# Even and odd heads taken together in two attention stages of a two-block transformer

## The diff under test

Layers a and b get an attention function of their own on TensorE, VectorE and ScalarE that goes through the units in pairs, an even head and the odd head of the same kind. The scores of the two heads are issued segment by segment in turn, and so are the weighted sums, chunk by chunk. Step j now has the scores of pair j, the transposes of pair j - 2 and the weighted sums of pair j - 3. Places for the probabilities and their transposes grow to four each, in parts of `work`; the gated output gets two halves of one part. VectorE takes one reciprocal for two units, and one maximum instruction over both segments of a unit.

```diff
+        def prob_slot(i):
+            return work[:, 0, :] if i % 4 == 3 else prob[:, i % 4, :]
+        def prob_t_slot(u):
+            return (prob_t[:, 0, :], prob_t[:, 1, :], work[:, 1, :], work[:, 3, :])[u % 4]
+        def gated_half(p):
+            return work[:, 2, p % 2 * TOK:(p % 2 + 1) * TOK]
+        def mixed_home(p):
+            return bank[(1, 2)[p % 2]][:, 0:TOK]
 # ScalarE
+            def attention_by_two(st):
+                for j in range(n // 2 + 6):
+                    for i in (2 * j, 2 * j + 1):
+                        s = bank[S_BANK[st][i % 4]]
+                        if i >= 4:
+                            act.wait_ge(*reached(st, "prob_turned", i - 3))
+                        act.wait_ge(*reached(st, "negmax", i + 1))
...
+                    for u in (2 * j - 4, 2 * j - 3):
+                        act.wait_ge(*reached(st, "prob_turned", u + 1))
+                        if u >= 4:
+                            act.wait_ge(*reached(st, "mixed", u - 3))
+                        nc.scalar.activation(prob_t_slot(u), bank[T_BANK[st][u % 2]][:], ACT.Copy).then_inc(stage_sem["prob_t"], 1)
...
 # VectorE
+                        nc.vector.tensor_reduce(negmax[:, i % 4, 0:len(segs)], s[:].rearrange("p (g n) -> p g n", g=len(segs)), AX.X, ALU.max,
+                                                negate=True).then_inc(stage_sem["negmax"], 1)
+                    if 0 < j <= n // 2:
+                        u = 2 * (j - 1)
+                        dve.wait_ge(*reached(st, "exp", u + 2))
+                        then(nc.vector.reciprocal(inv[:, two, 0:len(segs)], total[:, two, 0:len(segs)]), "inv")
...
 # TensorE
+            def attention_by_two(st):
+                for j in range(n // 2 + 4):
+                    if j < n // 2:
+                        if j >= 2:
+                            pe.wait_ge(*reached(st, "exp", 2 * j - 2))
+                        for g in range(len(plan[2 * j][1])):
+                            for i in (2 * j, 2 * j + 1):
+                                last = nc.tensor.matmul(bank[S_BANK[st][i % 4]][:, c0:c0 + nk], query_operand(st, h, q0),
+                                                        key_operand(st, h, k0, nk), start=True, stop=True)
...
+                    for u in (2 * j - 4, 2 * j - 3):
+                        pe.wait_ge(*reached(st, "prob", u + 1))
+                        if u >= 2:
+                            pe.wait_ge(*reached(st, "prob_t", u - 1))
+                        for k in range(4):
+                            last = nc.tensor.transpose(bank[T_BANK[st][u % 2]][:, k * P:(k + 1) * P], prob_slot(u)[:, k * P:(k + 1) * P], eye)
...
+                    v = 2 * j - 6
+                        pe.wait_ge(*reached(st, "prob_t", v + 2))
+                        for t, chunk, c, first, end in pieces:
+                            for u in (v, v + 1):
+                                par = u % 2 * HD
+                                last = nc.tensor.matmul(b[par:par + HD, t * P:(t + 1) * P], value_operand(st, plan[u][0], chunk),
+                                                        prob_t_slot(u)[:, c:c + P], start=first, stop=end)
...
-            attention("a")
+            attention_by_two("a")
...
-            attention("b")
+            attention_by_two("b")
```

More of the change, by code:

```diff
@@ L728, in linear @@
                         after(pos)
+            def attention_by_two(st):
+                plan = plans[st]
+                ends, n = group_ends(st), len(plan)
+                for j in range(n // 2 + 6):
+                    for i in (2 * j, 2 * j + 1):
+                        if i >= n:
+                            continue
+                        s = bank[S_BANK[st][i % 4]]
+                        if i >= 4:
+                            act.wait_ge(*reached(st, "prob_turned", i - 3))
+                        act.wait_ge(*reached(st, "negmax", i + 1))
+                        for g, (t, q0, k0, nk, c0) in enumerate(plan[i][1]):
+                            last = nc.scalar.activation(prob_slot(i)[:, c0:c0 + nk], s[:, c0:c0 + nk], ACT.Exp,
+                                                        bias=negmax[:, i % 4, g:g + 1], accum_out=total[:, i % 4, g:g + 1])
+                        last.then_inc(stage_sem["exp"], 1)
+                    for u in (2 * j - 4, 2 * j - 3):
+                        if not 0 <= u < n:
+                            continue
+                        act.wait_ge(*reached(st, "prob_turned", u + 1))
+                        if u >= 4:
+                            act.wait_ge(*reached(st, "mixed", u - 3))
+                        nc.scalar.activation(prob_t_slot(u), bank[T_BANK[st][u % 2]][:], ACT.Copy).then_inc(stage_sem["prob_t"], 1)
+                    u = 2 * (j - 5) + 1
+                    if u in ends:
+                        p = ends[u]
+                        act.wait_ge(*reached(st, "gated", p + 1))
+                        nc.scalar.activation(attended(0, st, p), gated_half(p), ACT.Copy).then_inc(stage_sem["out_hi"], 1)
             def attention(st, evac=None, split_limit=NS):
@@ L1096, in add_gates, with attention_by_two @@
                     nc.vector.tensor_tensor(g, bank[4 + n % 4][:], g, ALU.add).then_inc(sem("gate_ready"), 1)
+            def attention_by_two(st, gate, read_before):
+                plan = plans[st]
+                ends, n = group_ends(st), len(plan)
+                wait_used(dve, read_before)
+                for j in range(n // 2 + 7):
+                    for i in (2 * j, 2 * j + 1):
+                        if i >= n:
+                            continue
+                        h, segs, _ = plan[i]
+                        s = bank[S_BANK[st][i % 4]]
+                        dve.wait_ge(*reached(st, "scores", i + 1))
+                        if st == "b":
+                            dve.wait_ge(sem("b_bias_ready"), h + 1)
+                            ins = nc.vector.tensor_tensor(s[:, 0:TOK], s[:, 0:TOK], near_bias(h)[:, segs[0][0], :], ALU.add)
+                            ins.then_inc(sem("b_bias_used"), 1)
+                            dve.wait_ge(sem("b_bias_used"), i + 1)
+                        if i >= 4:
+                            dve.wait_ge(*reached(st, "exp", i - 3))
+                        nc.vector.tensor_reduce(negmax[:, i % 4, 0:len(segs)], s[:].rearrange("p (g n) -> p g n", g=len(segs)), AX.X, ALU.max,
+                                                negate=True).then_inc(stage_sem["negmax"], 1)
+                    if 0 < j <= n // 2:
+                        u = 2 * (j - 1)
+                        segs = plan[u][1]
+                        two = slice(u % 4, u % 4 + 2)
+                        dve.wait_ge(*reached(st, "exp", u + 2))
+                        then(nc.vector.reciprocal(inv[:, two, 0:len(segs)], total[:, two, 0:len(segs)]), "inv")
+                        for i in (u, u + 1):
+                            for g, (t, q0, k0, nk, c0) in enumerate(segs):
+                                pr = prob_slot(i)[:, c0:c0 + nk]
+                                last = nc.vector.tensor_scalar(pr, pr, inv[:, i % 4, g:g + 1], None, ALU.mult)
+                            last.then_inc(stage_sem["prob"], 1)
+                    u = 2 * (j - 6) + 1
+                    if u in ends:
+                        p = ends[u]
+                        dve.wait_ge(*reached(st, "out_hi", p + 1))
+                        dve.wait_ge(*reached(st, "gated", p + 1))
+                        nc.vector.tensor_tensor(attended(1, st, p), gated_half(p), attended(0, st, p).bitcast(F32), ALU.subtract)\
+                          .then_inc(stage_sem["out_lo"], 1)
+                    u = 2 * (j - 4) + 1
+                    if u in ends:
+                        p = ends[u]
+                        dve.wait_ge(*reached(st, "mixed", u + 1))
+                        if p >= 2:
+                            dve.wait_ge(*reached(st, "out_hi", p - 1))
+                            dve.wait_ge(*reached(st, "out_lo", p - 1))
+                        gate(p, mixed_home(p), gated_half(p)).then_inc(stage_sem["gated"], 1)
@@ L1280, in _ @@
             dve.wait_ge(emptied["act"], group_at["a_out"])
-            attention("a", gate_a, last_unit["a_in"])
+            attention_by_two("a", gate_a, last_unit["a_in"])
             gains(1)
@@ L1295, in _ @@
             dve.wait_ge(emptied["act"], emptied_by(group_at["b_in"] + 31)[1])
-            attention("b", gate_bx, last_unit["b_in"])
+            attention_by_two("b", gate_bx, last_unit["b_in"])
             add_gates(4, 6)
@@ L1685, in attended_form @@
                 return ("rows", t)
+            def attention_by_two(st):
+                plan = plans[st]
+                starts, n = group_starts(st), len(plan)
+                for j in range(n // 2 + 4):
[3 more added lines that the diff above has]
+                        for g in range(len(plan[2 * j][1])):
+                            for i in (2 * j, 2 * j + 1):
```

(26 more changed lines are left out.)

## The program it belongs to

```python
# layer a: 16 heads of 64, 4 key/value heads, 256 context keys + 256 own keys
s = jnp.einsum('bqkgd,bskd->bkgqs', qi, k_all).astype(jnp.float32) * ATTN_SCALE
p = jax.nn.softmax(s, axis=-1)
o = jnp.einsum('bkgqs,bskd->bqkgd', p, v_all)
yx = (o * jax.nn.silu(z)) @ w_out
# and the context's own queries, against the 256 context keys alone
sc = jnp.einsum('bqkgd,bskd->bkgqs', qc, kc).astype(jnp.float32) * ATTN_SCALE
oc = jnp.einsum('bkgqs,bskd->bqkgd', jax.nn.softmax(sc, axis=-1), vc)
# layer b: 16 heads, a window of 4 rows x 16 columns with a bias, and 256 context keys
s_nb = jnp.einsum('bqhd,bqkhd->bhqk', qr, kw) * ATTN_SCALE + bias
s_cx = jnp.einsum('bqhd,bshd->bhqs', qr, kc) * ATTN_SCALE
p = jax.nn.softmax(jnp.concatenate([s_nb, s_cx], axis=-1), axis=-1)
```

## Where the time went without the edit

| what | us |
|---|---|
| median of three runs | 2254.55 |
| the profiled execution's own time | 2253.31 |
| its span in the trace | 2251.5 |
| TensorE busy in the span | 2127.4 (94%) |
| VectorE busy | 1521.8 (68%) |
| ScalarE busy | 1256.6 (56%) |

### Its profile

The page is one execution under the profiler, slowest core; times in us unless marked ns, Lnnn a source line. Parts: engine busy times, 40 slices in busy tenths (PEclk is TensorE's granted clock), DMA queues, the critical chain, the costliest instruction groups (busy, mean ns, idle before and its releaser), DMA issues.

```text
span 2251.5 us, 28685 instructions
## 1 busy us (share of the span) xinstructions
PE 2127.4 (94%) x10833; PEld 1705.7 (76%) x10833; DVE 1521.8 (68%) x1591; ACT 1256.6 (56%) x1345; POOL 91.3 (4%) x83
## 2 busy tenths in 40 slices
PE   5989999899998988999986999999999999999997
PEld 3775567778567767998865788888888888888886
DVE  5673454522764645445456888988888889888885
ACT  5344452523544644344433677777777777777774
POOL 0110000000300004000002000000000000000000
PEclk9999999999999989999987999999999999999999
DMA  8335001443623523555434799999999999999993
GB/s 312 107 125 180 1 1 57 143 138 88 98 77 131 152 73 121 184 186 172 166 113 150 265 373 337 367 337 357 351 354 354 353 368 335 368 338 361 339 364 139
DMA packets 275586, 497.11 MB, mean 221 GB/s; under 512 B 25940, under 2 KB 52856, under 8 KB 275496
## 3 DMA queue, kind: packets, MB, share of 16 engines
q1 hardware_dynamic: 273104, 489.72, 63.3%
q0 software_dynamic: 944, 3.31, 0.4%
q10 hardware_dynamic: 1448, 2.86, 0.3%
HBM read 494.78 MB, written 1.07 MB: 220 GB/s over the span
## 4 chain that ended last, share of the span: by engine, by line
issue 47%; PE 43%; DVE 4%; ACT 3%; DMA 1%; POOL 1%; SPq 1%; DVEq 0%; POOLq 0%; ACTq 0%; PEldq 0%
PE bank L1585 10%; PE bank L1587 10%; PE bank L1586 9%; PE bank L1706 5%; PE bank L1736 5%; PE bank L1721 2%; ACT w_hi L653 1%; PE bank L1639 1%; DVE w_lo L993 1%; SPq L539 1%; DMA first_raw_q<-in_w_mod 1%; PE bank L1710 1%; ACT prob L688 0%; DVE h_lo L1064 0%; DVE negmax L1166 0%
## 5 line engine op out<-in xcount | busy, mean ns | idle before, releaser
L993 DVE TENSOR_TENSOR w_lo<-raw,w_hi 128x2048 fp32r<-128x2048 f32 x117 | 268.2, 2299 | 309.5 <-ACT w_hi L653 309.4
L1377 DVE TENSOR_TENSOR w_lo<-raw,w_hi 128x2048 fp32r<-128x2048 f32 x165 | 373.6, 2288 | 63.5 <-ACT w_hi L905 63.5
L1377 DVE TENSOR_TENSOR w_lo_x<-raw_x,w_hi_x 128x2048 fp32r<-128x2048 f32 x165 | 376.8, 2291 | 47.2 <-ACT w_hi_x L905 46.9
L905 ACT ACTIVATE w_hi_x<-raw_x 128x2048 fp32r<-128x2048 f32 x168 | 323.0, 1923 | 129.9 <-PE bank L1587 129.9
L905 ACT ACTIVATE w_hi<-raw 128x2048 fp32r<-128x2048 f32 x168 | 322.2, 1918 | 50.6 <-PE bank L1587 49.6
L653 ACT ACTIVATE w_hi<-raw 128x2048 fp32r<-128x2048 f32 x117 | 222.5, 1908 | 199.5 <-PE bank L1587 194.7
L1585 PE MATMUL bank<-h_hi,w_hi 128*128 128x256 f32 (+1 forms) x864 | 259.3, 300 | 5.2 <-DVE w_lo L993 2.8
L1587 PE MATMUL bank<-h_hi,w_lo 128*128 128x256 f32 (+1 forms) x864 | 257.1, 298 | 0.0
L1586 PE MATMUL bank<-h_lo,w_hi 128*128 128x256 f32 (+1 forms) x864 | 256.8, 297 | 0.0
L1585 PE MATMUL bank<-w_hi,xe_hi 128*128 128x512 f32 x612 | 246.1, 402 | 1.4 <-DVE xe_lo L1428 1.4
L1587 PE MATMUL bank<-w_hi,xe_lo 128*128 128x512 f32 x612 | 241.9, 395 | 0.0
(11 more groups left out here) (262 smaller groups left out, 3602.6 us busy)
## 6 DMA issues: line engine op xcount, KB each, us to landing
raw<-in_e_w SPq DMA_DIRECT2D x168, 1024.0 KB, 6.7
raw_x<-in_e_w SPq DMA_DIRECT2D x168, 1024.0 KB, 7.2
raw<-in_w SPq DMA_DIRECT2D x33, 1024.0 KB, 5.3
raw<-in_w_qkv SPq DMA_DIRECT2D x24, 1024.0 KB, 5.1
raw<-in_w_mod SPq DMA_DIRECT2D x19, 1024.0 KB, 5.4
raw<-in_b_w_in SPq DMA_DIRECT2D x16, 1024.0 KB, 5.5
raw<-in_a_w_in SPq DMA_DIRECT2D x9, 1024.0 KB, 5.2
raw<-in_w_o SPq DMA_DIRECT2D x8, 1024.0 KB, 5.0
```

The source lines that it names most:

```text
L905: nc.scalar.activation(ring6(w_hi, w_hi_x, n, 1)[:, 0, :], ring6(raw, raw_x, n, 1)[:, 0, :], ACT.Copy).then_inc(x_hi_ready, 1)
L993: nc.vector.tensor_tensor(w_lo[:, m % NSPLIT, :], raw_unit(m), w_hi[:, m % NSPLIT, :].bitcast(F32), ALU.subtract).then_inc(lo_ready, 1)
L1377: nc.vector.tensor_tensor(ring6(w_lo, w_lo_x, n, 1)[:, 0, :], ring6(raw, raw_x, n, 1)[:, 0, :], ring6(w_hi, w_hi_x, n, 1)[:, 0, :].bitcast ...
```

## On the chip

New time over old: 0.9711, so faster.

The changed kernel takes 2191.39 us (median of four runs, 2183.29 to 2192.88) where the kernel before, beside it, takes 2253.66 us. The ratio is 0.9711, with a 95% interval of 0.9691 to 0.973: 62 us less.

What follows compares the result with a forecast made beforehand. TensorE was taken to bound both attention stages, and VectorE and ScalarE after the overlap. Savings of 24 x 1.3 + 16 x 0.9 = 45 us less 6 us fill and drain gave 2254.5 - 39 = 2215 us, range 2198 to 2246 us.

Steps and rivals of the forecast that it cites:

- TensorE bounds both stages, and the halves overlap.: Attention stages a and b: TensorE busy 134.0 of 137 and 85.4 of 90 us; neighbouring matmuls on opposite halves may overlap.
- A pair costs TensorE 1.1 + 1.2 + 1.1 = 3.4 us.: Both stages: scores, transposes and weighted sums of two units cost TensorE about 3.4 us instead of 5.32 if halves overlap.
- With waits between them I take 4.1 us in a: Stage a: VectorE (3.1 us a pair) and ScalarE (about 2.9) then bound; 24 pairs go from some 5.4 to 4.1 us.
- 4.4 us in b, 16 x 0.9 = 14 us less 3 for the longer pipeline.: Stage b: with VectorE busy 3.8 us a pair, pairs go from 5.3 to 4.4 us; about 3 us more fill and drain.
- 6 us for a longer fill and drain, 3 in each stage.: Both stages: the pipeline by pairs costs about 3 us more to fill and drain in each, 6 us against the gain.

Runs made afterwards that it cites:

- the three experiments that keep the bias: The changed kernel with both units of a pair on the same half (2229.31 us), sums head by head (2195.76 us), or scores not neighbours (2224.16 us).

## Afterwards

### Why the prediction was wrong in size: right on the overlap, wrong on what then bounds stage a

The main cause of the 62 us: scores and weighted sums of an even and an odd head use opposite halves of TensorE's array and now run at the same time. A pair of units, one of an even head and one of the odd head beside it, takes 3.11 us of TensorE instead of 5.32 us. With both units of a pair put on the same half, in 32 of the 40 pairs and with waits and lookahead of the change kept, the pair takes 4.82 us and the kernel 2229.3 us instead of 2191.4. So 1.71 of the 2.21 us come from the halves and 0.50 from going by pairs. With only the scores parted by transposes, the pair takes 4.30 us and the kernel 2224.2 us.

- *TensorE bounds both stages, and the halves overlap.* Right for the kernel before, and right on the overlap. No row before the change showed such an overlap. After it, sixteen matmul records take the 1.02 us that eight took. The Trainium skill, "TensorEngine Tiling (Array Packing)", section Tiling Modes, says that tiles can execute in parallel; this case's trace agrees, for f32 operands, by these numbers.
- *A pair costs TensorE 1.1 + 1.2 + 1.1 = 3.4 us.* Nearly right: 1.06 + 1.02 + 1.02 = 3.11 us. Eight transposes in one run take 1.02 us, not twice the 0.6 of four. A pair turns three times between kinds of matmul where two units turned six times; with the overlap taken away, the pairing alone still saves 0.50 us a pair. The Trainium skill, "TensorEngine Tiling (Array Packing)", section Tiling Modes, says that changing the tiling mode drains TensorE; the 0.50 us fit that, and no run here tells the drain from the other parts of pairing.
- *"With waits between them I take 4.1 us in a".* This is the step that failed. It let VectorE and ScalarE bound the stage once TensorE needed less, and added about a microsecond of waits to a VectorE busy time of 3.1 us a pair. TensorE still bounds stage a. Between 240 and 269 us after the change, it is busy for 29.0 of 29.0 us and VectorE for 24.3, ScalarE for 23.8 (windows view):

```profile
core 0: us, PE busy (x) PEld busy (x) DVE busy (x) ACT busy (x) POOL busy (x), PEclk, DMA share, GB/s
240.00:269.00 29.00, 29.00 (x265) 19.28 (x264) 24.26 (x57) 23.77 (x60) 0.00 (x0) 1.00 0.01 2
```

  Their work and their waits lie wholly under TensorE's 3.11 us. That the lookahead by pairs lets them is argued; no run shortened it. From 229.9 to 290.1 us the mean pair is 3.17 us, the last 8 pairs of the stage (the context's queries, 3.23 to 3.48 us) included. 24 pairs x (4.1 - 3.17) us = 22 us, nearly the whole miss of 24 us (2215 forecast, 2191 measured); the misses of the other terms about cancel.
- *4.4 us in b, 16 x 0.9 = 14 us less 3 for the longer pipeline.* Forecast 11 us, measured 15.3. From the third pair on, a pair takes 3.98 us on average. But the reason given, VectorE's busy time, came second: the bias's transfers could not keep up with the faster stage. GpSimd's wait for them stood in the groups by line of before, stage b, hidden while a pair took 5.3 us:

```profile
L1554 POOL TENSOR_TENSOR bias_b<-bias_b,ident 128x512 f32<-128x512 f32 x15 | 20.6, 1370 | 42.3 <-DMA bias_b<-in_b_rpb 42.3
```

  GpSimd's 16 adds, one for each head's bias, start every 4.19 us on average before the change and every 4.32 us after it. A pair uses up one head's bias on average: that was enough for 5.32 us a pair and is not for 3.11. Without the wait for the bias the stage shrank from 71.1 to 62.3 us.
- *6 us for a longer fill and drain, 3 in each stage.* Right in the sum by luck. The first weighted sum comes 10.9 us after the first scores in stage a (8.5 before) and 12.2 in stage b (6.6 before). But the stage less its pairs at their mean time leaves 5.5 us in a (81.6 - 24 x 3.17) where it left 6.2 (133.9 - 48 x 2.66), so nothing is added; in b it leaves 7.4 us (71.1 - 16 x 3.98) where it left 1.3 (86.4 - 32 x 2.66), and in it VectorE waits 3.75 us for the last head's bias.
- Not foreseen: 6.5 us come back outside the two stages (2.1 between them, 4.4 behind). In the first 84 us behind stage b the granted clock is 0.90, and was 0.94 before; where the rest lies was not traced. In the profiles of the three experiments that keep the bias, the same code behind stage b took 1598.8 to 1602.3 us, so some of the 4.4 us varies from run to run.

### What to carry to other kernels

Matmuls that use 64 rows or 64 columns should stand in the queue beside ones that use the other half: here that nearly halved both kinds (1.91 to 1.06 us and 1.89 to 1.02 us a pair), without a single matmul less. When the bound engine gets faster, estimate a stage's next time first as the largest of the engines' busy times; where enough work is in flight, as in stage a here, the others' waits vanish under the slowest engine, so add waits only where a row shows them. And ask what feeds the stage from outside: in stage b, transfers that kept pace at 5.3 us a pair became the new limit when TensorE needed 3.1.

### What the runs showed of the hardware

Matmuls need not start in the order of the queue when they use opposite halves. With the sums queued head by head, the second head's first matmul record started 0.49 us after the first head's, ahead of three of the first head's eight; the heads are told apart by the even steps of the starts. The pair's sums took 1.51 us so, 1.02 when alternating, and 1.89 on one half. The Trainium skill, "TensorE: Matmul & The Clock Gate", section Part 3: Packing small matmuls, says that matmuls start and end strictly in program order; these records differ, and the measurement decides.

The granted clock of stage b was 1.00 before the change and 0.90 after it. After the change TensorE waited there: behind a wait of 2.43 us for ScalarE and one of 0.79 us for VectorE, the stretch from 521 to 527 us ran at 0.50, that is at 1.2 GHz, and the next four score records took 2.08 us where they take 1.13:

```profile
519.09 1.13 PE L1786 MATMUL bank<-k_b,q_b 64*128 64x512 f32 x4 [2.43 <-ACT prob L755]
521.00 1.97 PE L1797 MATMUL bank<-ident,prob 128*128 128x128 f32 x8 [0.79 <-DVE prob L1168]
522.90 2.08 PE L1786 MATMUL bank<-k_b,q_b 64*128 64x512 f32 x4
```

GpSimd's add of the bias holds up VectorE's scaling, which reads and writes SBUF. In layer b before the change, the timeline has this pair:

```profile
598.52 1.27 POOL L1554 TENSOR_TENSOR bias_b<-bias_b,ident 128x512 f32<-128x512 f32 x1 [2.58 <-DMA bias_b<-in_b_rpb]
...
598.64 1.42 DVE L1175 TENSOR_SCALAR prob<-prob,inv 128x512 f32<-128x512 f32 x1
```

The scaling took 1.42 us there and takes 0.48 to 0.49 us without such a neighbour. It ended 0.28 us behind the add. In layer b of all six profiles, each of the 18 scalings that started with over 0.2 us of an add still to run ended 0.28 to 0.29 us behind that add. VectorE's maximum, which reads PSUM, took its 0.69 us beside an add too. No experiment took GpSimd's work away, so this is read from the traces alone.
